# Hybrid encoder layer on eight cores: the first prompt as four mixers and then four MLPs, and the long sequence's tiles and transforms placed inside the down-projections

**Profiler page.** The page is one execution under the profiler, slowest core; times in us unless marked ns, Lnnn a source line. Parts: engine busy times, 40 slices in busy tenths (PEclk is TensorE's granted clock), DMA queues, the critical chain, the costliest instruction groups (busy, mean ns, idle before and its releaser), DMA issues.

```text
span 3004.0 us, 49460 instructions; the slowest of 8 cores (2990.9 to 3004.0 us)
## 1 busy us (share of the span) xinstructions
PE 2715.7 (90%) x16357; PEld 1347.1 (45%) x16357; DVE 1351.4 (45%) x1906; ACT 1069.0 (36%) x2109; POOL 602.2 (20%) x700
## 2 busy tenths in 40 slices
PE   4777777855679999999999999999999999999998
PEld 3444445533234444444444454444444444444453
DVE  3655544433435263453624446253452634446242
ACT  3656543433323241323414134241432414234131
POOL 2343233522412120111202112120121201112000
PEclk9999887977689999999999999999999999999999
DMA  7676789697893523444343433523444243443423
GB/s 198 208 222 203 232 257 230 161 211 199 159 160 122 165 92 132 134 134 146 109 156 109 139 119 134 174 85 120 147 134 154 99 147 120 137 130 122 159 85 119
DMA packets 162914, 455.14 MB, mean 152 GB/s; under 512 B 34965, under 2 KB 55725, under 8 KB 161907
## 3 DMA queue, kind: packets, MB, share of 16 engines
q1 hardware_dynamic: 142303, 381.14, 39.8%
q0 software_dynamic: 17200, 59.13, 9.6%
q10 hardware_dynamic: 3168, 11.72, 1.0%
HBM read 400.03 MB, written 96.72 MB: 165 GB/s over the span
## 4 chain that ended last, share of the span: by engine, by line
PE 67%; SPq 2%; DVE 1%; issue 1%; ACT 1%; POOL 1%; another core or an unknown queue 0%; DMA 0%; DVEq 0%; ACTq 0%; POOLq 0%
PE ps L1375 22%; PE ps L1361 19%; PE ps L1313 10%; PE ps L1344 3%; PE ps L1327 3%; PE ps L1322 3%; PE ps L1269 2%; SPq L1406 2%; PE ps L1240 1%; PE ps L1296 1%; PE ps L1336 1%; PE ps L1262 1%; DVE xn L1552 1%; ACT junk L1471 0%
## 5 line engine op out<-in xcount | busy, mean ns | idle before, releaser
L1375 PE MATMUL ps<-sb,sb 128*128 128x512 bf16 x3072 | 666.9, 379 | 0.4
L1361 PE MATMUL ps<-sb,sb 128*128 128x512 bf16 x2688 | 610.8, 381 | 7.7 <-DMA sb<-wup_bf 7.7
L1375 PEld LDWEIGHTS ps<-sb,sb 128*128 128x128 bf16 x3072 | 299.7, 98 | 365.6 <-issue 5.9
L1361 PEld LDWEIGHTS ps<-sb,sb 128*128 128x128 bf16 x2688 | 261.5, 98 | 324.9 <-issue 17.8
L1565 DVE TENSOR_TENSOR sb<-ps,sb 128x512 f32<-128x512 f32 x192 | 131.2, 689 | 589.9 <-PE ps L1375 542.3
L1616 DVE TENSOR_TENSOR sb<-sb 128x512 bf16<-128x512 f32 x384 | 264.9, 714 | 288.9 <-ACT sb L1535 286.2
L1535 ACT ACTIVATE sb<-ps 128x512 f32<-128x512 f32 x384 | 225.4, 598 | 402.0 <-PE ps L1361 367.3
L1313 PE MATMUL ps<-sb,sb 128*128 128x512 bf16 x1536 | 348.7, 380 | 0.2 <-issue 0.2
L1636 POOL TENSOR_TENSOR sb<-sb,sb 128x512 bf16<-128x512 bf16 x184 | 210.8, 1165 | 683.7 <-ACT sb L1483 683.6
L1662 POOL TENSOR_TENSOR mT<-sb,sb 128x512 bf16<-128x512 f32 x96 | 121.2, 1263 | 1065.7 <-DVE sb L1599 1065.7
L1471 ACT ACTIVATE xn<-sb 128x1024 bf16<-128x1024 f32 x48 | 50.1, 1045 | 635.9 <-DVE sb L1565 635.9
(11 more groups left out here) (128 smaller groups left out, 2758.3 us busy)
## 6 DMA issues: line engine op xcount, KB each, us to landing
sb<-wup_bf SPq DMA_DIRECT2D x192, 512.0 KB, 3.3
sb<-wdn_bf SPq DMA_DIRECT2D x192, 512.0 KB, 3.3
sb<-xsr SPq DMA_DIRECT2D x81, 512.0 KB, 4.9
sb<-xp SPq DMA_DIRECT2D x64, 512.0 KB, 7.8
yp<-sb SPq DMA_DIRECT2D x32, 512.0 KB, 3.9
xnT_scr<-sb SPq DMA_DIRECT2D x48, 256.0 KB, 6.9
sb<-xnT_scr SPq DMA_DIRECT2D x12, 1024.0 KB, 13.2
us<-u_s SPq DMA_DIRECT2D x19, 432.0 KB
```

Of the source, the lines that this page charges most:

```text
L1361: ins = e.matmul(b.tile[:, :], lhsT=wups[j % 3][:, kt, (f % 2) * 128:(f % 2 + 1) * 128], rhs=xnT[st % 2][:, :, kt, :], start=(kt == 0), st ...
L1375: ins = e.matmul(b.tile[:, :], lhsT=actT[:, i * 4 + f, t * 128:(t + 1) * 128], rhs=wdns[j % 4][:, f, :], start=(i == 0 and f == 0), stop=( ...
```

**Old kernel.**

- time, median of 3 runs: 3000.89 us (2999.99 to 3001.93)
- span of the profiled execution: 3004.0 us (its eight cores: 2990.9 to 3004.0)
- TensorE matmul (PE) busy: 2715.7 us, 90% of the span
- VectorE (DVE) busy: 1351.4 us, 45%
- ScalarE (ACT) busy: 1069.0 us, 36%
- GpSimd (POOL) busy: 602.2 us, 20%
- HBM read and written: 400.03 and 96.72 MB
- longest sum of waits on PE: 47.3 us, transposes for the normalised tile

**Reference program.**

```python
z = rms_norm(h, norm_g) @ w_in                  # 1024 -> q 512, k 128, v 128, u 512, gates 2048
a = window_attention(rope(q), rope(k), v, sink) @ w_attn_out
f = fourier_mix(u) @ w_fourier                  # real part of an FFT over all rows and 128 channels
merged = sigmoid(g_a + b) * a + sigmoid(g_f + b) * f
h = h + merged @ w_out                          # the mixer
h = h + square(relu(rms_norm(h, g2) @ w_up)) @ w_down      # the MLP, 1024 -> 4096 -> 1024
y = rms_norm(h, g3)
```

**Modification.** The long sequence's 66 tiles leave the front, which keeps the meta tile, the 32 prompt tiles and the first prompt's transform. The tiles and the three long transform steps go into the down-projections, which have 64 slots of four matmuls each; `beside` runs after each slot. The second prompt's transform stands in the down-projection of strip 0, the tiles from strip 1 on (3 slots each, 6 where a tile has keys), the long transform in strips 6 and 7. The first prompt's four strips run their mixers in a row and then their MLPs. The residual and the transposed input of each go through HBM between. In those mixers the gate weights and w_out stay in SBUF. w_up and w_dn are cast to HBM during them by GpSimd's DMA, 32 pieces of 128 x 2048. From strip 4 on the gate weights and w_out stream through the same ring of 8 buffers as w_up and w_dn. Sigmoid becomes tanh of half the argument, with the factors folded into the VectorE operations behind it.

```diff
-    order_f = [FS, FP[0], FP[1]]
-    for (F, i0, i1) in ((FS, ends[2] + 4, i_m), (FP[0], i_m + 2, N + 2)):
-        where = [(i, q) for i in range(i0, i1) for q in range(4)]
-    in_tail = [(FP[1], m) for m in range(len(FP[1].steps))]
+    where = [(i, q) for i in range(ends[0] + 5, N + 2) for q in range(4)]
...
+    begin = {}
+    st_, s_ = 1, 4
+    for i in range(SL.N):
+        if s_ > (55 if i in SL.ki else 58):
+            st_, s_ = st_ + 1, 4
+        begin[i] = (st_, s_)
+        SL.par[i] = st_ % 2
+        s_ += 6 if i in SL.ki else 3
...
+    for (F, kind, st, a, b) in ((FP[1], "A", 0, 3, 28), (FP[1], "B", 0, 36, 62), (FS, "A", 6, 2, 59), (FS, "B", 7, 2, 45),
+                                (FS, "C", 7, 47, 63)):
+        m0, m1 = F.first(kind), F.last(kind) + 1
+        for m in range(m0, m1):
+            f_begin[(F.tag, m)] = (st, a + (b - a) * (m - m0) // (m1 - m0))
...
+            def beside(st, slot):
+
+                for i in tiles_at(st, slot):
+                    pe_transposed(e, SL, i)
+                for i in tiles_at(st, slot - 6):
+                    pe_permuted(e, SL, i)
+                for i in tiles_at(st, slot - 2):
+                    pe_product_u(e, SL, i)
+                for i in tiles_at(st, slot - 3):
+                    pe_product_q(e, SL, i)
+                for i in tiles_at(st, slot - 4):
+                    pe_product_vk(e, SL, i)
+                for (F, m) in f_at(st, slot):
+                    pe_fourier(e, F, m, RFL)
...
+            def down_product(st):
+
+                for hf in range(2):
+                    for i in range(8):
+                        w = ring4[ringed(e, st, 28 + hf * 8 + i)]
...
+                        for t in range(4):
...
+                            for f in range(4):
+                                ins = e.matmul(b.tile[:, :], lhsT=actT[:, i * 4 + f, t * 128:(t + 1) * 128],
+                                               rhs=w[:, f, :], start=(i == 0 and f == 0), stop=(i == 7 and f == 3))
...
+                            beside(st, hf * 32 + i * 4 + t)
...
+            for st in range(NM):
+                e.wait_ge(S_xnl[st % 2].sem, S_xnl[st % 2].after(st // 2))
+                for c in range(8):
+                    gated(st, c, RGM, RAFM)
+                e.wait_ge(S_wout.sem, V_WOUT)
+                out_product(st, wo_res)
+            for st in range(NM):
+                e.wait_ge(S_xnl[st % 2].sem, S_xnl[st % 2].after((st + NM) // 2))
+                for (what, f) in mixes[st]:
+                    if what != "U":
+                        attention(st + 1, what, f)
+                        continue
+                    up_product(st, f, RUP4 if f < 4 else RUP)
...
+                down_product(st)
...
-                            e.activation(out=tmps[(2 * c + j) % 4][:, :], in_=b.tile[:, :], func=AF.Sigmoid,
-                                         bias=bg[:, col:col + 1]).then_inc(b.free, 1)
+                    e.activation(out=tmps[(2 * c + j) % 4][:, :], in_=b.tile[:, :], func=AF.Tanh, scale=0.5,
+                                 bias=bg[:, col:col + 1]).then_inc(b.free, 1)
...
+            for st in range(NM):
+                first_cast, n_cast = (0, 4, 12, 22)[st], (4, 8, 10, 10)[st]
+                for c in range(8):
+                    inside(st, c, 0)
+                    inside(st, c, 1)
+                    merged(st, c)
+                    for k in range(first_cast + n_cast * c // 8, first_cast + n_cast * (c + 1) // 8):
+                        cast_mlp(k)
```

More of the change, by code:

```diff
@@ new lines, in build_program @@
+    d_end = A.cur
+    TB_p = at("TB_p", [128, KA_P, 2, 2, NBO_P], BF16, xl_off)
+    TB_s = at("TB_s", [128, KA_S, 2, 2, 2, NBO_S], BF16, d_off)
+    tbs_bytes = KA_S * 8 * NBO_S * 2
+    y_off = d_off + tbs_bytes
+    assert y_off + 5 * 4096 <= d_end and xl_off + KA_P * 4 * NBO_P * 2 <= d_end
+    tmp_off = A.cur
+    tmps = [A.alloc([128, 512], F32) for _ in range(4)]
+    relu_off = A.cur
+    relus = [A.alloc([128, 512], F32) for _ in range(4)]
+    pts_off = A.cur
+    pts = [A.alloc([128, 512], BF16) for _ in range(4)]
@@ new lines, in build_program @@
+    xh = A.alloc([128, 4, D], F32)
+    ring_off = A.cur
+    A.cur += NRING * 4096
+    act_off = A.cur
+    actT = A.alloc([128, 32, 512], BF16)
+    pa.end = A.cur
+    pb = Arena(nc, tmp_off, q_off)
+    xnT = [xnT0, xnT1]
+    ring8 = [at("ring8_%d" % k, [128, 8, 256], BF16, ring_off + 4096 * k) for k in range(NRING)]
+    ring2 = [at("ring2_%d" % k, [128, 2, D], BF16, ring_off + 4096 * k) for k in range(NRING)]
+    ring4 = [at("ring4_%d" % k, [128, 4, 512], BF16, ring_off + 4096 * k) for k in range(NRING)]
@@ L304, in build_program @@
+    Yb_s = [at("Yb_s%d" % k, [128, 2 * KC_S, 512], BF16, off)
+            for k, off in enumerate((y_off, y_off + 8192, tmp_off, x1_off))]
+    souts = [at("sout%d" % k, [128, 512], BF16, x1_off + 1024 * k) for k in range(8)]
     banks = [Bank(nc, es, "ps%d" % i, [128, 512], F32) for i in range(8)]
@@ L357, in take, with stored, all_stored @@
         return b
[L362 to L376, removed]
+    def stored(e, slot, m):
+        s_ = slot[m % len(slot)]
+        e.wait_ge(s_.sem, s_.after(m // len(slot)))
+    def all_stored(e, slot, n):
+        for m in range(max(0, n - len(slot)), n):
+            stored(e, slot, m)
+    tiles_p = [dict(sq=0, src=meta[:, :], n=128, nu=NMETA, uto=[(s, u_p[s, 0:NMETA, :]) for s in range(2)], kvb=18,
+                    qt=None)]
+    ends = []
     for s in range(2):
@@ L379, in build_program @@
             r0 = NMETA + j * 128
[L380 to L397, removed]
+            tiles_p.append(dict(sq=s, src=xp[s, j * 128:(j + 1) * 128, :], n=128, nu=128,
+                                uto=[(s, u_p[s, r0:r0 + 128, :])], kvb=j, qt=s * 16 + j))
@@ new lines, in build_program @@
+        ends.append(len(tiles_p) - 1)
+    tiles_l = [dict(sq=2, src=xsr[LS - HALO:LS, :], n=128, nu=128, uto=[], kvb=0, qt=None)]
+    for j in range(64):
+        tiles_l.append(dict(sq=2, src=xsr[j * 128:(j + 1) * 128, :], n=128, nu=128,
+                            uto=[(2, u_s[j * 128:(j + 1) * 128, :])], kvb=j + 1 if j < 17 else None,
+                            qt=32 + j if j < 16 else None))
+    keys, rest = tiles_l[0:18], tiles_l[18:65]
+    tiles_l = []
+    for k, t in enumerate(keys):
+        tiles_l += [t] + rest[47 * k // 18:47 * (k + 1) // 18]
@@ new lines, in behind, with read_by_pe, pe_transposed @@
+    def behind(st, slot):
+        return ring_no(st, 28 + slot // 4) + NRING + 1
+    load_at = {}
+    for i in range(SL.N):
+        if i >= 3:
+            st, s = begin[i - 3]
+            load_at.setdefault(behind(st, s - 2), []).append(("x", i, 0))
+    def read_by_pe(e, S, i):
+        filled(e, S.key("vk" if i in S.ki else "u", i))
+    def pe_transposed(e, S, i):
+        n = S.tiles[i]["n"]
+        e.wait_ge(S.S_xn.sem, S.S_xn.after(i))
+        for hf in range(2):
+            b = take(e, S.rt, S.key("T", i, hf))
+            for k in range(4):
+                kt = hf * 4 + k
+                ins = e.matmul(b.tile[:, k * 128:k * 128 + n], lhsT=S.xns[i % len(S.xns)][0:n, kt * 128:(kt + 1) * 128],
+                               rhs=ident[0:n, 0:n], start=True, stop=True)
+            ins.then_inc(b.full, 1)
@@ new lines, in pe_product_u, with pe_product_q @@
+    def pe_product_u(e, S, i):
+        nu, xT = S.tiles[i]["nu"], S.xnT(i)
+        for hf in range(2):
+            freed(e, S.key("T", i, hf))
+        if i in S.ui:
+            b = take(e, S.rm, S.key("u", i))
+            for kt in range(8):
+                ins = e.matmul(b.tile[0:nu, :], lhsT=xT[:, kt, 0:nu], rhs=Wu[:, kt, :], start=(kt == 0), stop=(kt == 7))
+            ins.then_inc(b.full, 1)
+    def pe_product_q(e, S, i):
+        xT = S.xnT(i)
+        if i in S.qi:
+            b = take(e, S.rm, S.key("q", i))
+            for g in range(4):
+                for kt in range(8):
+                    ins = e.matmul(b.tile[:, g * 128:(g + 1) * 128], lhsT=Wqkv[:, kt, g * 128:(g + 1) * 128],
+                                   rhs=xT[:, kt, :], start=(kt == 0), stop=(kt == 7))
+            ins.then_inc(b.full, 1)
@@ new lines, in pe_product_vk @@
+    def pe_product_vk(e, S, i):
+        n, nu, xT = S.tiles[i]["n"], S.tiles[i]["nu"], S.xnT(i)
+        if i in S.ki:
+            b = take(e, S.rm, S.key("vk", i))
+            for kt in range(8):
+                e.matmul(b.tile[0:n, 0:128], lhsT=xT[:, kt, 0:n], rhs=Wqkv[:, kt, 640:768], start=(kt == 0), stop=(kt == 7))
+            for kt in range(8):
+                ins = e.matmul(b.tile[:, 128:128 + nu], lhsT=Wqkv[:, kt, 512:640], rhs=xT[:, kt, 0:nu],
+                               start=(kt == 0), stop=(kt == 7))
+            ins.then_inc(b.full, 1)
@@ new lines, in pe_permuted @@
+    def pe_permuted(e, S, i):
+        nu = S.tiles[i]["nu"]
+        if i in S.ki:
+            b, u = PS.at(S.key("vk", i))
+            m = S.ki[i]
```

(123 more changed lines are left out.)

2293 lines of the change are left out of this document (1280 added, 1013 removed).

**Outcome.** Change in run time: -3.1%.

The changed kernel took 2909.56 us (median of 5 runs) against 3001.93 us for the kernel before in the same runs. The ratio is 0.9687 with a 95% interval of 0.9672 to 0.9702, so it is 3.1% faster, or 94 us of 3002. The forecast had 2805 us and a range that ended at 2875: the side was right and the size was not.

A forecast was written before the change was run, and what follows sets the result against it. The prediction held that TensorE bounds the later strips while nothing is full in the front. It summed 3001 - 507 + 293 = 2787 us, added 20 for casts and waits, and gave 2805 us, range 2755 to 2875.

The forecast's parts named there:

- What leaves: 507 us.: Front: 66 of 99 tiles at 6.6 us each leave, so the first gates start near 300 us, not 807.52.
- What comes back: 293 us of matmuls.: TensorE's path after the front: 151 us for 66 tiles, 63 for the 18 with keys, 43 and 36 for transforms.
- The rival that tiles in these places stall the in-order TensorE by 3 us each: Moved tiles: each of 66 loses 3 us on norm and evacuation; with the casts, 3035 us; chance of slower 0.06.
- The rival's other half: First MLP: the casts hold it up and cost 50 us more; with the tile stalls, 3035 us; chance of slower 0.06.
- I add 20 us for casts and for short waits.: Four mixers and slots: an estimated 20 us for casts of some 50 MB and TensorE's short waits on tiles.
- The tanh and its factors: Gates' tanh and the folded factors: held to lie off the path, with no time charged.

**Why the prediction had the side right and the gain twice too large.**

**Main cause of the outcome.** The long sequence's 66 tiles and its transform were moved from a stretch where TensorE had time to spare into down-projections where it has none. There they cost little more than their own matmuls: of the 296 us by which seven down-projections grew, 39 were waits of TensorE. With this work left out, the old kernel took 377 us less (ratio 0.8745) and the changed one 294 us less (2605.6 against 2899.8 us). The difference, 83 us, is most of the 94 us gained (80 of 99 by the spans of the same four cores). The rest of the change nearly cancels. Taking the second prompt's transform, the casts of w_up and the loads of the gate weights and w_out out of the front saves 117 us of it (the first gates at 431.8 us against 315.1, with no long work in the one front and none in the other). Behind it the same work and its waits cost 24 us for the transform, 60 in the first prompt's mixers and its first two strips' up-projections, and 14 at the gates of the first long strip.

**"What leaves: 507 us."** The first gates were forecast at 300 us and came at 315.1, 492 us earlier than before. The tiles ended at 262 us for 257 forecast, and the wait for the next block of streams (22.8 us) and the first attention, at clock 0.61, made it 53 us to the gates for 45. The size of this step held to 3%, but its reasoning did not: it divided the front evenly over 99 tiles, 6.6 us each, which would make the long ones and the transforms between them at least 435 us. Leaving them out gave 376. The rest of the 492 us are the second prompt's transform and the transfers that left.

**"What comes back: 293 us of matmuls."** The down-projections of strips 0 to 7 grew by 320 us, and 45 of those are waits of TensorE. That leaves 275 us of matmuls and clock, 18 fewer than forecast. This step was right to 7%. The rival that tiles in these places stall the in-order TensorE by 3 us each did not come about: its waits for a long tile's norm are 21.7 us in all, or 0.3 us a tile. Nearly all of it is 6.9 us once in each of three down-projections, where the first tile's norm comes behind the last attention's reciprocal of 3.35 us on VectorE and then behind ScalarE's own steps. The rival's other half, that the casts hold up the first MLP and cost 50 us, came about in part: with the casts left out the kernel took some 30 us less.

**"I add 20 us for casts and for short waits."** This is the step that failed, and it was an estimate with no row of waits under it. The waits and slower stretches came to about 119 us: 45 in the slots between the down-projections' matmuls, 14 at the gates of the first long strip, and 60 in the four mixers and the up-projections of the first two strips (83.5 above their base, less the 23.3 that the kernel before already lost in its first strip and that stayed in the forecast's sum). The forecast did compare the casts' bytes with the mixers' length and found that they fill most of it. It then charged them next to nothing, as if transfers that fit into the time delayed no other load. The runs showed that such loads were late, and they split the 83.5:

- With the casts of w_up and w_dn left out, the last mixer and the first up-projections went from 139.5 to 113.2 us: 26 us, with the 21.7 us that TensorE had waited there for w_up. The loads of w_up stand in SyncE's queue behind a store of the transposed input and its load back, and from the one to the other 21.3 us passed with the casts and 5.2 without. The other mixers lost 3.
- With the four casts of w_out issued 50 to 70 us later, V's load for the second strip landed after 14.2 us instead of 30.5, and the wait for it fell from 18.7 us to 2.3. The first three mixers lost 19 us, and 17 on the mean of the cores.
- With both edits the two gains added up. Of the 83.5 us there then remained 23 in the mixers, 18 of them waits for GpSimd, and 12 in the second strip's up-projections. Of those 12, some 9 are waits, for w_up and for ScalarE. They were there in each of these runs, and their cause stays open.

While TensorE waited for V its clock fell to 0.50 of full, the 1.2 GHz level. That cost some 4 us beyond the wait: with the wait 16.4 us shorter the first mixer became 16.5 shorter, though other waits in it grew by 4.

The Trainium skill, "TensorE: Matmul & The Clock Gate", in the part on the clock gate, names these two levels and ties the fall to idle time. The trace agrees with it: 0.50 from 335 to 347 us with TensorE busy for 0.21 of 12 us, and 1.00 in the same window where V came in time.

**The place of the casts.** The prediction did not price what it gains to have them out of the front. Put back there, one piece a tile, they made the kernel 63 us slower (0.9897 against 0.9687): the front took 105 us more and 40 came back behind it. In the front the DMA engines were already at 0.72 without them; with them they stood at 0.90, and TensorE's clock in that stretch fell from 0.97 to 0.82.

**The tanh and its factors** were held to be off the path. No run isolates them, and nothing in the phases points to them.

The sum of the misses: 15 us in the front, 18 too many for matmuls, 99 too few for waits, and some 7 for the profiled execution's own span before (3004.0 for 3001), the rounding of 2807 to 2805 and the base lengths. That is the 103 us between 2805 and 2907.8.

**What to carry to other kernels.**

Work that leaves a half-idle stage for a full one is not charged at its old price: leave it out of each kernel in turn, and the difference of the two is what the move is worth. Inside a stage bound by TensorE, a sum of matmul times gave the price to 7% here (293 us for 275). The waits have to be looked for elsewhere, where the change puts transfers: ask of each stretch what else the DMA engines do in it, which small load TensorE needs next, and whether the clock is at full when it waits.

A load whose data is ready early is better not issued behind a store that waits for the end of a strip. Here the load of the Fourier output stood there and TensorE waited 12 us for it; that the order is the cause is read from the trace, and no run changed it.

Before a difference between two runs is put down to a phase, look at what stands at its border, and on more than one core. The wait for w_up moved across it from run to run and from core to core, and made 9 us seem won in the mixers.

**What the hardware did that was not expected.**

A load of 288 KB took 30.5 us behind twelve casting transfers of GpSimd and 14.2 us behind eight. The number under way explains this better than the number issued. By the casts' issue times and their median times to landing (22.9 to 30.3 us), an estimate is that eight were under way in the one case when the load was issued, and four in the other.

The slow clock was cheaper than it looked. It stood at 0.50 in the wait of 18.7 us and at 0.90 in the 28 us behind it, and yet cost some 4 us on top of the wait.
